# The end of a two-layer encoder kernel: the last two value units by column half, and the final norm on two engines

## The chip, the cores and the metric

The kernel runs on one core of a Trainium2 chip. The metric is the device time of one execution in microseconds (us); the median of three runs is compared. Times in the profile are counted from the first instruction.

## What is computed

The reference is an encoder of two layers over 256 tokens of width 1024, in float32. Each layer adds a token mixer (a gated DeltaNet in layer 0, a Mamba-2 scan in layer 1) and then an expert-retrieval mixer (PEER) to the residual stream, and a norm closes the program:

```python
for i in range(DEPTH):                                   # DEPTH = 2
    x = x + mixer(_rmsnorm(x, norm_mix[i]))
    x = x + _peer(_rmsnorm(x, norm_ffn[i]), ...)
return _rmsnorm(x, norm_final)

def _rmsnorm(x, w):
    y = x * lax.rsqrt(jnp.mean(x * x, axis=-1, keepdims=True) + NORM_EPS)
    return y * w
```

The last step of `_peer` is `y = act @ v_tab`: for each token the weights of 16,384 experts, most of them zero, times a table of 16,384 rows of 1024. This product and the last `_rmsnorm` are what the change touches.

## The kernel before

Tokens lie on the 128 partitions in NT = 2 tiles (t = 0, 1); `x_sb` holds the residual stream as [128, 2, 1024]. The table of values is streamed in P = 128 units of 512 KB through a ring of four buffers. SP loads a unit, ACT rounds each half of it (512 columns) to fp32r into `w_hi` (`split_half`, line 1475), and in this stage DVE subtracts to get the rest into `w_lo` (`rest_of_half`, line 941). `w_hi` and `w_lo` have four slots, so two units. The expert weights of a unit are cut in the same way by DVE into `p_ag_hi` and `p_ag_lo` (`parts`, lines 1430 and 1431), two buffers by the parity of the unit; `parts(i)` waits until PE has used unit i - 2.

PE multiplies in order of the units (`values`, which calls `rows_of`): for each column half hf and each token tile t three matmuls of 128x512 (`part_mm`: hi by hi, hi by lo, lo by hi), all through line 369, into bank 4 + 2t + hf. So a unit is 12 matmuls, and four banks collect the sum over all 128 units. Each half of a unit ends with a signal `half_used`. Units 0 to 3 and 124 to 127 are written out, the others lie in loops.

Behind the last unit:

1. DVE's `residual` (line 949) waits for `half_used` of the last unit's half hf and adds two banks to `x_sb`, then the two of the other half.
2. ACT's `norm_squares(4)` (line 1502) squares and sums each piece of 128x512 when it has been added; it loaded the table for the root before that.
3. DVE's `norm_stats` (lines 901 to 908) makes the mean; ACT takes the root (line 1507); DVE makes `n_rstd`, and multiplies it by -0.5 (line 1465).
4. DVE waits for `last_gain`, the final norm's weight repeated over the partitions (512 KB into ring buffer 0, SP, line 359; SP issues it when `half_used` says that PE has used everything), and scales `x_sb[:, t, :]` by `n_rstd` and `last_gain`, 128x1024 at a time (line 1468).
5. SP stores each tile t behind its scaling (line 362), and waits for both stores.

GpSimd has no work in this stage. Each engine takes its instructions strictly in the written order.

Of the kernel before, what the change touches and what calls it, by code (L numbers as in the profile page):

```python
# [30 lines left out]
ALU = mybir.AluOpType  # L31
# [3 lines left out]
P = 128  # L35
D = 1024
KD = D // P
T = 256
NT = T // P
EPS = 1e-6  # L40
# [71 lines left out]
def hybrid_encoder(nc, a, out):  # L112
    order, at, tables = weight_stream(a)
    ctx = ExitStack()
    with ctx:
# [3 lines left out]
        def sem(name):  # L119
            return ctx.enter_context(nc.semaphore(name))  # L120
# [44 lines left out]
        h_tok = arena[:, 14336:14336 + NT * D].rearrange("p (t d) -> p t d", t=NT)  # L165
        h_junk = arena[:, 18432:18432 + D]
        last_gain = ring[:, 0, :]

        ident = const[:, C_EYE, :]
        upper = const[:, C_UPI, :]  # L170
# [6 lines left out]
        n_ss = tiny(2, NT)  # L177
# [46 lines left out]
        def by_block(v, level):  # L224
# [80 lines left out]
            "squares", "mean", "root", "h", "hT_psum", "hT"))  # L305
        row_hi, row_lo, picks, n_hTlo, oT_lo, keys_loaded, s_wg_loaded = sem("row_hi"), sem("row_lo"), sem("picks"), sem("n_hT_lo"), sem("oT_lo"), sem("keys_loaded"), sem("s_wg_loaded")
        x_added = sem("x_added")
        oT_psum, oT_ready, o_ready = sem("oT_psum"), sem("oT_ready"), sem("o_ready")

        SEM = {s: sem(s) for s in (  # L310
# [3 lines left out]
            "s_gate_ps s_gateb s_gexp s_yg s_zs s_centred s_conved s_silued s_gact s_da s_cum s_cumsb s_nac s_tokps s_toksb s_skip "  # L314
            "s_cbps s_cb s_bc s_floor s_logdt masked s_zraw s_e s_sum s_m s_yps s_y s_ss s_mean s_root "
            "p_q p_sps p_s p_ex p_exd p_key p_Tps p_Tsb p_hot p_hotS p_hotB p_dist p_mapps p_mul p_gelu p_gated p_ag_hi p_ag "
            "finished stored").split()}
        N_SMALL = 11

        block = ctx.enter_context(nc.Block())  # L320
# [2 lines left out]
        @block.sync  # L323
        def _(sp):
            for t in range(NT):
                sp.dma_start(x_sb[:, t, :], a["x"][:, t, :]).then_inc(x_loaded[t], 16)

            def load_unit(n):

                if n >= RING:  # L330
                    sp.wait_ge(lo_ready, 2 * (n - RING + 1))
                sp.dma_start(ring[:, n % RING, :], order[n][1]).then_inc(landed[n % RING], 16)

            def load_tables(lyr):
                n0 = tables[lyr]
                U, V = a["peer_u"][lyr], a["peer_v"][lyr]

                def one(k, table, i, it=0, tiles=0):

                    sp.wait_ge(lo_ready, it * 8 + 2 * (n0 + k - RING + 1))  # L340
                    src = table[bass.ds(it * tiles + i, 1)].rearrange("a p c -> p (a c)") if tiles else table[i]
                    sp.dma_start(ring[:, (n0 + k) % RING, :], src).then_inc(landed[(n0 + k) % RING], 16)

                for base, table in ((0, U), (P, V)):
                    with sp.Fori(0, P // 4) as it:
                        for q in range(4):
                            one(base + q, table, q, it, 4)

            n = 0
            while n < len(order):  # L350
                if order[n] is None:
                    load_tables(0 if n == tables[0] else 1)
                    n += 2 * P
                else:
                    load_unit(n)
                    n += 1

            sp.wait_ge(half_used, 2 * len(order))
            sp.dma_start(last_gain, a["norm_final"].partition_broadcast(P)).then_inc(last_gain_loaded, 16)
            for t in range(NT):  # L360
                sp.wait_ge(SEM["finished"], t + 1)
                sp.dma_start(out[:, t, :], x_sb[:, t, :]).then_inc(SEM["stored"], 16)
            sp.wait_ge(SEM["stored"], 16 * NT)


        @block.tensor
        def _(pe):
# [429 lines left out]
            def values(lyr, i, n, it=0, tiles=0, first=False, last_one=False):  # L797
                pe.wait_ge(SEM["p_ag"], it * tiles + (P * lyr + i + 1))
                rows_of(n, lambda p, t: p_ag[p][:, i % 2, t * P:(t + 1) * P], first, last_one, it, 8)

            def experts(lyr):
                n0 = tables[lyr]
                for i in range(4):
                    hidden(lyr, i, n0 + i)
                with pe.Fori(0, TURN_AT // 4 - 1) as it:
                    for i in range(4, 8):
                        hidden(lyr, i, n0 + i, it, 4)

                pe.wait_ge(SEM["p_key"], lyr + 1)
                mm(PS[7][:, T:T + P], ident, iota)  # L810
                for e in range(2):
                    for t in range(NT):
                        v = flat(p_key[:, e, t * PH:(t + 1) * PH, :], "h k")
                        pe.transpose(PS[6][:, e * T + t * P:e * T + (t + 1) * P], v, ident)
                for t in range(NT):
                    last = pe.transpose(PS[7][:, t * P:(t + 1) * P], flat(p_gate[:, t * PH:(t + 1) * PH, :], "h k"), ident)
                last.then_inc(SEM["p_Tps"], 1)
                with pe.Fori(0, (EARLY - TURN_AT) // 4) as it:
                    for i in range(TURN_AT, TURN_AT + 4):
                        hidden(lyr, i, n0 + i, it, 4)  # L820

                def maps4(it, q, first):

                    if not first:

                        pe.wait_ge(SEM["p_mul"], it * 4 + (64 * lyr + q - 3))
                    pe.wait_ge(SEM["p_hotB"], it * 4 + (64 * lyr + q + 1))
                    for u in range(4):
                        if u < 3:
                            pe.wait_ge(SEM["p_hot"], it * 12 + (3 * T // 4 * lyr + 3 * q + u + 1))  # L830
                        else:
                            pe.wait_ge(SEM["p_hotS"], it * 4 + (T // 4 * lyr + q + 1))
                        o = PS[2 + q][:, u * P:(u + 1) * P]
                        mm(o, p_B[:, q % 2, u, :], p_A[:, 4 * (q % 2) + u, 0, :], True, False)
                        mm(o, p_B[:, q % 2, u, :], p_A[:, 4 * (q % 2) + u, 1, :], False, True).then_inc(SEM["p_mapps"], 1)

                def hidden_and_maps(it, first=False):
                    for q in (0, 2):
                        for i in (EARLY + 1 + q, EARLY + 2 + q):
                            hidden(lyr, i, n0 + i, it, 4)  # L840
                        maps4(it, q, first)
                        maps4(it, q + 1, first)

                hidden(lyr, EARLY, n0 + EARLY)
                hidden_and_maps(0, True)
                with pe.Fori(1, T // 16) as it:
                    hidden_and_maps(it)
                for i in range(EARLY + 1 + T // 4, P):
                    hidden(lyr, i, n0 + i)
                n1 = n0 + P  # L850
                pe.wait_ge(SEM["p_mul"], 64 * (lyr + 1))
                for i in range(4):
                    values(lyr, i, n1 + i, first=i == 0)
                with pe.Fori(0, P // 4 - 2) as it:
                    for i in range(4, 8):
                        values(lyr, i, n1 + i, it, 4)
                for i in range(P - 4, P):
                    values(lyr, i, n1 + i, last_one=i == P - 1)

            pe.wait_ge(const_loaded, 32)  # L860
            turn_h(0)
# [12 lines left out]
        def _(dve):  # L874
# [24 lines left out]
            def norm_stats(i):  # L899
                dve.wait_ge(n_sq, 2 * NT * (i + 1))  # L900
                dve.scalar_tensor_tensor(n_ms, n_ss[:, 0], EPS, n_ss[:, 1], ALU.add, ALU.add).then_inc(n_mean, 1)
                dve.wait_ge(n_mean, i + 1)
                link(dve.reciprocal(n_inv, n_ms))
                dve.wait_ge(n_rooted, i + 1)

                link(dve.tensor_tensor(n_inv, n_inv, n_root, ALU.mult))
                link(dve.tensor_tensor(n_new, n_inv, n_root, ALU.mult))
                link(dve.scalar_tensor_tensor(n_rstd, n_new, 3.0, n_inv, ALU.subtract, ALU.mult))
# [35 lines left out]
            def residual(last_unit):  # L944
                for hf in range(2):
                    dve.wait_ge(half_used, 2 * last_unit + hf + 1)
                    for t in range(NT):
                        v = x_sb[:, t, hf * 512:(hf + 1) * 512]
                        dve.tensor_tensor(v, PS[4 + 2 * t + hf][:, :], v, ALU.add).then_inc(x_added, 1)
# [467 lines left out]
            def experts(lyr):  # L1417
# [28 lines left out]
                for i in range(P - 4, P - 2):  # L1446
                    rest_of_unit(n1 + i + 2)
                    parts(i + 2)
                residual(n3 - 1)

            dve.memset(n_root, 1.0).then_inc(root_primed, 1)
            for t in range(NT):
# [8 lines left out]
            norm(3)  # L1461
            route(1)
            experts(1)
            norm_stats(4)
            link(dve.tensor_scalar(n_rstd, n_rstd, -0.5, None, ALU.mult))
            dve.wait_ge(last_gain_loaded, 16)
            for t in range(NT):
                dve.scalar_tensor_tensor(x_sb[:, t, :], x_sb[:, t, :], n_rstd[:, t:t + 1], last_gain, ALU.mult, ALU.mult
                                         ).then_inc(SEM["finished"], 1)


        @block.scalar
        def _(act):
# [365 lines left out]
            route(1)  # L1839
            experts(1)  # L1840
            norm_squares(4)


        @block.gpsimd
# [175 lines left out]
```

## Time and profile before

| | |
|---|---|
| median of 3 runs | 2133.73 us (2133.16 to 2134.52) |
| the profiled execution, its own time | 2135.4 us |
| its span, first to last instruction | 2133.6 us |
| PE busy in the span | 98% |
| mean granted clock of PE | 0.993 |
| last matmul starts at | 2123.72 us |
| stores of the result, issue to landing | 2.7 us each (512 KB) |

The profiled execution is 1.67 us above the median of the runs. In a timeline row the first number is the start in us from the start of the span, the second the duration, then engine, line, operation, output and inputs, and in brackets how long the engine had been idle and what ended that. "SPq" and "ACTq" are the DMA issues of these engines.

### The profile page before, as it was taken

To read this page: it belongs to the slowest core of one execution; us is meant where nothing else is said; L and a number is where in the kernel's file an instruction comes from. 1 tells how busy PE (TensorE), PEld (TensorE's weight loads), DVE (VectorE), ACT (ScalarE), POOL (GpSimd) and SP (SyncE) were. 2 spreads that over 40 slices of the span, in tenths; PEclk is the share of its full clock that TensorE was granted. 3 is DMA by queue.
4 is the path that set the end of the run, shared out by engine and by line. 5 is a ranking of instruction groups with operands and counts; after the bars stand their busy time and mean duration, and the time that the engine had idled before them with its cause. 6 is when DMAs were issued, how large, how long until landed. Compare 5 with 4: busy or idle time off the path is not lost.

```text
span 2133.6 us, 46218 instructions
## 1 busy us (share of the span) xinstructions
PE 2092.8 (98%) x14444; PEld 1925.4 (90%) x14444; DVE 1482.6 (69%) x3351; ACT 1291.5 (61%) x2613; POOL 1033.2 (48%) x831
## 2 busy tenths in 40 slices
PE   7999999999999999999999999999999999999998
PEld 6989899999999988888899988999999998888886
DVE  4776419947888577777767662399288885777776
ACT  6765455577777544444477775556777774444444
POOL 6751578887777400000066548788877773000000
PEclk9999999999999999999999999999999999999999
DMA  5520255555454666666645226455544556666664
GB/s 167 168 66 15 92 166 170 185 169 166 151 155 156 192 194 192 194 190 194 196 134 163 82 89 185 154 184 177 179 151 154 157 157 188 193 192 195 189 195 148
DMA packets 94162, 343.68 MB, mean 161 GB/s; under 512 B 10720, under 2 KB 10784, under 8 KB 93696
## 3 DMA queue, kind: packets, MB, share of 16 engines
q1 hardware_dynamic: 92880, 338.21, 51.3%
q0 software_dynamic: 912, 4.07, 0.7%
q8 instruction: 48, 0.79, 0.1%
q10 hardware_dynamic: 288, 0.34, 0.1%
q14 instruction: 34, 0.28, 0.0%
HBM read 341.53 MB, written 1.05 MB: 161 GB/s over the span
## 4 chain that ended last, share of the span: by engine, by line
PE 84%; POOL 8%; issue 4%; ACT 2%; DVE 1%; DMA 1%; POOLq 0%; DVEq 0%; ACTq 0%
PE bank L369 82%; POOL w_lo L1867 8%; DMA small<-in_ssd_d 0%; PE bank L541 0%; ACT w_hi L1475 0%; ACT arena L1475 0%; PE bank L394 0%; DVE arena L1039 0%; PE bank L463 0%; PE bank L753 0%; DMA ring<-in_norm_final 0%; POOL small L1860 0%; PE bank L623 0%; DVE arena L1067 0%; PE bank L638 0%
## 5 line engine op out<-in xcount | busy, mean ns | idle before, releaser
L1867 POOL TENSOR_TENSOR w_lo<-ring,w_hi 128x512 fp32r<-128x512 f32 x744 | 947.6, 1298 | 621.3 <-ACT w_hi L1475 605.9
L1475 ACT ACTIVATE w_hi<-ring 128x512 fp32r<-128x512 f32 x1280 | 801.0, 629 | 516.3 <-PE bank L369 507.5
L369 PE MATMUL bank<-hT_hi,w_hi 128*128 128x256 f32 x2688 | 771.1, 287 | 5.8 <-POOL w_lo L1867 3.6
L369 PE MATMUL bank<-hT_lo,w_hi 128*128 128x256 f32 x2688 | 760.9, 283 | 0.0
L369 PE MATMUL bank<-hT_hi,w_lo 128*128 128x256 f32 x2688 | 760.7, 283 | 0.0
L369 PEld LDWEIGHTS bank<-hT_hi,w_hi 128*128 128x128 f32 x2688 | 515.6, 192 | 11.2 <-POOL w_lo L1867 6.2
L369 PEld LDWEIGHTS bank<-hT_lo,w_hi 128*128 128x128 f32 x2688 | 516.1, 192 | 0.1
L369 PEld LDWEIGHTS bank<-hT_hi,w_lo 128*128 128x128 f32 x2688 | 515.9, 192 | 0.0
L941 DVE TENSOR_TENSOR w_lo<-ring,w_hi 128x512 fp32r<-128x512 f32 x536 | 378.0, 705 | 197.1 <-ACT w_hi L1475 191.6
L369 PE MATMUL bank<-w_hi,p_ag_hi 128*128 128x512 f32 x1024 | 398.4, 389 | 0.0
L369 PE MATMUL bank<-w_lo,p_ag_hi 128*128 128x512 f32 x1024 | 398.4, 389 | 0.0
L369 PE MATMUL bank<-w_hi,p_ag_lo 128*128 128x512 f32 x1024 | 398.3, 389 | 0.0
L369 PEld LDWEIGHTS bank<-w_hi,p_ag_hi 128*128 128x128 f32 x1024 | 192.2, 188 | 40.1
L369 PEld LDWEIGHTS bank<-w_lo,p_ag_hi 128*128 128x128 f32 x1024 | 192.2, 188 | 39.8
L369 PEld LDWEIGHTS bank<-w_hi,p_ag_lo 128*128 128x128 f32 x1024 | 192.2, 188 | 39.6
L1370 DVE SCALAR_TENSOR_TENSOR p_A<-bank,work 128x256 f16<-128x256 f32 x384 | 162.2, 478 | 34.6 <-PE bank L369 22.3
L369 PE MATMUL bank<-arena 128*128 128x128 f32 (+2 forms) x1072 | 134.4, 279 | 7.6 <-ACT arena L1475 3.8
L369 PEld LDWEIGHTS bank<-arena 128*128 128x128 f32 x1072 | 130.1, 194 | 11.2 <-issue 3.0
L968 DVE SCALAR_TENSOR_TENSOR arena<-bank,small,arena 128x254 f32<-128x254 f32 x192 | 92.5, 482 | 47.2 <-ACT arena L1475 42.0
L1431 DVE TENSOR_TENSOR p_ag_lo<-arena,p_ag_hi 128x256 fp32r<-128x256 f32 x256 | 110.7, 433 | 8.9
L1391 DVE TENSOR_TENSOR arena<-bank,arena 128x256 f32 (+1 forms) x130 | 54.5, 419 | 64.7 <-ACT bank L1774 42.2
L1383 DVE SCALAR_TENSOR_TENSOR arena<-bank,arena 128x512 f32 (+1 forms) x128 | 87.8, 686 | 8.3 <-DVE arena L1383 2.2
(259 smaller groups left out, 2041.9 us busy)
## 6 DMA issues: line engine op xcount, KB each, us to landing
ring<-in_peer_u SPq DMA_DIRECT2D x256, 512.0 KB, 3.5
ring<-in_peer_v SPq DMA_DIRECT2D x256, 512.0 KB, 3.7
ring<-in_peer_wq SPq DMA_DIRECT2D x32, 512.0 KB, 3.5
ring<-in_gdn_qkv SPq DMA_DIRECT2D x24, 512.0 KB, 3.6
ring<-in_ssd_xbc SPq DMA_DIRECT2D x24, 512.0 KB, 3.6
ring<-in_ssd_z SPq DMA_DIRECT2D x16, 512.0 KB, 3.4
ring<-in_ssd_out SPq DMA_DIRECT2D x16, 512.0 KB, 3.5
ring<-in_gdn_z SPq DMA_DIRECT2D x8, 512.0 KB, 3.5
```

What stands on the lines that cost most here:

```text
L369: return pe.matmul(o, w, r, start=first, stop=last)
L941: dve.tensor_tensor(w_part[1][:, s, :], ring[:, n % RING, hf * 512:(hf + 1) * 512], w_part[0][:, s, :].bitcast(F32), ALU.subtract).then_in ...
L968: ins = dve.scalar_tensor_tensor(o, bank[:, lo + s:hi + s], taps[:, tile, j:j + 1], o, ALU.mult, ALU.add)
L1370: dve.scalar_tensor_tensor(p_A[:, 4 * (q % 2) + u], lane, p_T[:, 0, tok], p_T[:, 2:4, tok].to_broadcast([P, 2, P]), ALU.is_equal, ALU.mult ...
L1383: dve.scalar_tensor_tensor(v, PS[2 + q % 4][:, :].rearrange("p (t i) -> p i t", t=4), 1.0 / GATE_SCALE, v, ALU.mult, ALU.mult).then_inc(SE ...
L1391: dve.tensor_tensor(row, PS[i % 2][:, 0:T], row, ALU.mult).then_inc(SEM["p_gated"], 1)
L1431: dve.tensor_tensor(p_ag[1][:, i % 2, :], v, p_ag[0][:, i % 2, :].bitcast(F32), ALU.subtract).then_inc(SEM["p_ag"], 1)
L1475: return act.activation(o, i, ACT.Copy, scale=scale)
L1867: pool.tensor_tensor(w_part[1][:, s, :], ring[:, n % RING, hf * 512:(hf + 1) * 512], w_part[0][:, s, :].bitcast(F32), ALU.subtract).then_i ...
```

## The change

The last two value units of layer 1 are computed by column half: both units' first halves, then both units' second halves, so that two banks are finished before the last 12 matmuls. PE waits for the weights (`p_ag`) of both units ahead of that. Each bank has a signal of its own (`sum_done`). The load of the norm's weight waits for `lo_ready` (all `w_lo` written) in place of `half_used`. DVE multiplies the weight by -0.5 first, adds the banks, and writes x times weight (`gained`, in columns of `arena` that are free by then) for three of the four pieces ahead of the root. The scaling by `n_rstd` is then done in pieces of 128x512: two on DVE, two on ACT, each with a store of 256 KB, two from SP and two from ACT.

```diff
+        gained = arena[:, 0:NT * D].rearrange("p (t d) -> p t d", t=NT)
+        sum_done, gained_ready, last_rstd = sem("sum_done"), sem("gained_ready"), sem("last_rstd")
@@ SP
-            sp.wait_ge(half_used, 2 * len(order))
+            sp.wait_ge(lo_ready, 2 * len(order))
             sp.dma_start(last_gain, a["norm_final"].partition_broadcast(P)).then_inc(last_gain_loaded, 16)
-            for t in range(NT):
-                sp.wait_ge(SEM["finished"], t + 1)
-                sp.dma_start(out[:, t, :], x_sb[:, t, :]).then_inc(SEM["stored"], 16)
-            sp.wait_ge(SEM["stored"], 16 * NT)
+            for t in (1, 0):
+                sp.wait_ge(SEM["finished"], 2 - t)
+                sp.dma_start(out[:, t, D // 2:], x_sb[:, t, D // 2:]).then_inc(SEM["stored"], 16)
+            sp.wait_ge(SEM["stored"], 16 * 2 * NT)
@@ PE, end of experts(lyr)
-                for i in range(P - 4, P):
-                    values(lyr, i, n1 + i, last_one=i == P - 1)
+                if lyr == 0:
+                    for i in range(P - 4, P):
+                        values(lyr, i, n1 + i, last_one=i == P - 1)
+                    return
+                for i in range(P - 4, P - 2):
+                    values(lyr, i, n1 + i)
+                pe.wait_ge(SEM["p_ag"], P * (lyr + 1))
+                for hf in range(2):
+                    for i in (P - 2, P - 1):
+                        s = half(n1 + i, hf)
+                        for t in range(NT):
+                            last = part_mm(PS[4 + 2 * t + hf][:, :], lambda p: p_ag[p][:, i % 2, t * P:(t + 1) * P],
+                                           lambda p: w_part[p][:, s, :], False, i == P - 1)
+                            if i == P - 1:
+                                last.then_inc(sum_done, 1)
@@ DVE
-                residual(n3 - 1)
+                if lyr == 0:
+                    residual(n3 - 1)
+            def last_norm():
+                def halves(hf, t):
+                    return x_sb[:, t, hf * 512:(hf + 1) * 512], gained[:, t, hf * 512:(hf + 1) * 512], last_gain[:, hf * 512:(hf + 1) * 512]
+                def add(hf, t):
+                    dve.wait_ge(sum_done, 2 * hf + t + 1)
+                    x, _, _ = halves(hf, t)
+                    dve.tensor_tensor(x, PS[4 + 2 * t + hf][:, :], x, ALU.add).then_inc(x_added, 1)
+                def gain(hf, t):
+                    x, xg, g = halves(hf, t)
+                    dve.wait_ge(x_added, 12 + 2 * hf + t + 1)
+                    dve.tensor_tensor(xg, x, g, ALU.mult).then_inc(gained_ready, 1)
+                dve.wait_ge(last_gain_loaded, 16)
+                link(dve.tensor_scalar(last_gain, last_gain, -0.5, None, ALU.mult))
+                add(0, 0)
+                add(0, 1)
+                gain(0, 0)
+                gain(0, 1)
+                add(1, 0)
+                add(1, 1)
+                gain(1, 0)
+                dve.wait_ge(n_sq, 2 * NT * 5)
+                dve.scalar_tensor_tensor(n_ms, n_ss[:, 0], EPS, n_ss[:, 1], ALU.add, ALU.add).then_inc(n_mean, 1)
+                dve.wait_ge(n_mean, 5)
+                link(dve.reciprocal(n_inv, n_ms))
+                dve.wait_ge(n_rooted, 5)
+                link(dve.tensor_tensor(n_inv, n_inv, n_root, ALU.mult))
+                link(dve.tensor_tensor(n_new, n_inv, n_root, ALU.mult))
+                dve.scalar_tensor_tensor(n_rstd, n_new, 3.0, n_inv, ALU.subtract, ALU.mult).then_inc(last_rstd, 1)
+                dve.wait_ge(last_rstd, 1)
+                x, _, g = halves(1, 1)
+                dve.scalar_tensor_tensor(x, x, n_rstd[:, 1:2], g, ALU.mult, ALU.mult).then_inc(SEM["finished"], 1)
+                x, xg, _ = halves(1, 0)
+                dve.wait_ge(gained_ready, 3)
+                dve.tensor_scalar(x, xg, n_rstd[:, 0:1], None, ALU.mult).then_inc(SEM["finished"], 1)
-            norm_stats(4)
-            link(dve.tensor_scalar(n_rstd, n_rstd, -0.5, None, ALU.mult))
-            dve.wait_ge(last_gain_loaded, 16)
-            for t in range(NT):
-                dve.scalar_tensor_tensor(x_sb[:, t, :], x_sb[:, t, :], n_rstd[:, t:t + 1], last_gain, ALU.mult, ALU.mult
-                                         ).then_inc(SEM["finished"], 1)
+            last_norm()
@@ ACT, behind norm_squares(4)
+            act.wait_ge(gained_ready, 2)
+            act.wait_ge(last_rstd, 1)
+            for t in range(NT):
+                copy(x_sb[:, t, 0:D // 2], gained[:, t, 0:D // 2], n_rstd[:, t:t + 1]).then_inc(SEM["scaled"], 1)
+                act.wait_ge(SEM["scaled"], t + 1)
+                act.dma_start(out[:, t, 0:D // 2], x_sb[:, t, 0:D // 2]).then_inc(SEM["stored"], 16)
```

## Rows read from the trace of the kernel before

**Rows 1.** The page's first line.

```profile
span 2133.6 us, 46218 instructions
```

**Rows 2.** Chain that ended last, 2095 us to the end: start, us, what.

```profile
2094.87 29.25 PE bank L369 x129
...
2124.14 3.69 DMA ring<-in_norm_final
...
2127.95 1.28 DVE x_sb L1468
2129.23 1.20 DVEq L115
```

**Rows 3.** Timeline of PE: the first and the last matmul of the last two units (24).

```profile
2118.51 0.39 PE L369 MATMUL bank<-w_hi,p_ag_hi 128*128 128x512 f32 x1
...
2123.72 0.39 PE L369 MATMUL bank<-w_hi,p_ag_lo 128*128 128x512 f32 x1
```

**Rows 4.** Timelines of DVE in short windows, 2119 us to the scaling.

```profile
2119.38 0.69 DVE L941 TENSOR_TENSOR w_lo<-ring,w_hi 128x512 fp32r<-128x512 f32 x1 [0.61 <-ACT w_hi L1475]
...
2120.31 0.42 DVE L1431 TENSOR_TENSOR p_ag_lo<-arena,p_ag_hi 128x256 fp32r<-128x256 f32 x1
...
2122.79 1.29 DVE L949 TENSOR_TENSOR x_sb<-bank,x_sb 128x512 f32<-128x512 f32 x2 [2.06 <-PE bank L369]
...
2124.15 1.29 DVE L949 TENSOR_TENSOR x_sb<-bank,x_sb 128x512 f32<-128x512 f32 x2
...
2126.30 0.16 DVE L901 SCALAR_TENSOR_TENSOR small<-small 128x2 f32<-128x2 f32 x1 [0.86 <-ACT arena L1502]
...
2127.45 0.17 DVE L1465 TENSOR_SCALAR small<-small 128x2 f32<-128x2 f32 x1
```

**Rows 5.** Timeline of ACT: the last square, and the root.

```profile
2125.57 0.61 ACT L1502 ACTIVATE arena<-x_sb 128x512 f32<-128x512 f32 x1
...
2126.56 0.20 ACT L1507 ACTIVATE small<-small 128x2 f32<-128x2 f32 x1 [0.29 <-DVE small L901]
```

**Rows 6.** Timeline of SP: its last issues.

```profile
2124.14 0.34 SPq L359 DMA_DIRECT2D ring<-in_norm_final  x1
2129.26 1.54 SPq L362 DMA_DIRECT2D out<-x_sb  x2
```

**Rows 7.** Groups by line and shape: count | busy us, mean ns | idle before.

```profile
L954 DVE TENSOR_SCALAR p_ag_lo<-const 128x128 fp32r<-128x128 f32 x2 | 0.4, 216 | 0.0
...
L1430 DVE CAST p_ag_hi<-arena 128x256 fp32r x248 | 71.0, 286 | 0.0
...
L915 DVE TENSOR_SCALAR arena<-x_sb,small 128x256 f32<-128x256 f32 x32 | 8.8, 347 | 0.1
...
L1475 ACT ACTIVATE arena<-bank,small 128x256 f32<-128x256 f32 x48 | 22.5, 469 | 23.6 <-PE bank L369 23.6
...
L1475 ACT ACTIVATE arena<-bank 128x256 f32<-128x256 f32 x32 | 12.3, 383 | 24.2 <-PE bank L369 24.2
```

**Rows 8.** Timeline of PE at two earlier stalls, and matmuls of 128x512 behind one.

```profile
125.17 1.29 PE L369 MATMUL bank<-arena 128*128 128x128 f32 x8 [2.64 <-ACT arena L1475]
...
1256.16 1.97 PE L369 MATMUL bank<-arena 128*128 128x64 f32 x8 [2.24 <-DVE arena L1208]
...
1264.81 0.63 PE L369 MATMUL bank<-w_lo,hT_hi 128*128 128x512 f32 x1
1265.24 0.63 PE L369 MATMUL bank<-w_hi,hT_lo 128*128 128x512 f32 x1
```

**Rows 9.** Windows: us, busy (count) of PE, PEld, DVE, ACT, POOL; PEclk; DMA share, GB/s.

```profile
126.00:129.40 3.40, 3.40 (x15) 3.11 (x14) 2.12 (x8) 1.20 (x5) 0.60 (x1) 0.50 0.75 263
...
1256.20:1266.00 9.80, 8.21 (x26) 6.77 (x27) 7.53 (x19) 7.32 (x14) 0.15 (x1) 0.50 0.18 54
```

**Rows 10.** The same view inside the two stores of the result.

```profile
2130.50:2131.50 1.00, 0.00 (x0) 0.00 (x0) 0.00 (x0) 0.00 (x0) 0.00 (x0) 0.50 1.01 406
```

**Rows 11.** Timeline of ACT: a DMA issue on ACT's own queue.

```profile
0.75 0.41 ACTq L1829 DMA_DIRECT2D const<-in_const  x1
```

More of the change, by code:

```diff
@@ L316, in hybrid_encoder @@
             "p_q p_sps p_s p_ex p_exd p_key p_Tps p_Tsb p_hot p_hotS p_hotB p_dist p_mapps p_mul p_gelu p_gated p_ag_hi p_ag "
-            "finished stored").split()}
+            "finished scaled stored").split()}
         N_SMALL = 11
```

## The prediction

> **What bounds the kernel now.** I read the page's first line, then the chain of waits that ended last, then the timelines of the last 15 us engine by engine, since the change touches nothing ahead of them. The span is 2133.6 us [rows 1]; the chain runs on PE up to the last matmul, then over the load of the norm's weight, two scalings and the last store [rows 2]. So PE sets the time up to 2124.11 (the last matmul starts at 2123.72 and takes 0.39), and its 24 last matmuls start (2123.72 - 2118.51) / 23 = 0.2265 us apart [rows 3].
>
> Behind that lies a tail of 9.5 us. DVE adds the banks, two operations 0.60 apart (1.29 - 0.69), twice, to 2124.15 + 1.29 = 2125.44; the mean starts at 2126.30, which is 0.86 after the last add, and the operation behind `n_rstd` starts 1.15 later, at 2127.45 [rows 4]. The scaling could start at about 2127.65 and starts at 2127.95 because the weight lands late [rows 2, 4]: the load was issued at 2124.14 and DVE goes on 3.81 later [rows 2, 6]. The stores are issued at 2129.26 and 2129.26 + 1.54 - 0.34 = 2130.46 [rows 6], and each lands 2.7 after its issue (the table), the last at 2133.16; 0.44 more closes the span. The reader is to see that 9.5 us is all that the tail can give, and that the change also places two new things in front of it.
>
> **Step 1: a wait on PE.** PE may begin unit 126 only when the weights of unit 127 are ready. These are written by DVE from 2120.31 to 2120.73 [rows 4], and cannot be earlier: they wait for the last `w_lo`, which waits for ACT, which waits for PE's unit 125. Unit 126 started at 2118.51 [rows 3]; now it starts at about 2120.8. Behind the waiting instruction are all 24 last matmuls. At the same pitch the four banks are finished by matmuls 9, 12, 21 and 24, at 2120.8 + 8, 11, 20 or 23 x 0.2265 + 0.39 = 2123.0, 2123.7, 2125.7 and 2126.4. So PE ends 2.3 us later than before.
>
> **Step 2: the load moves forward.** The last `w_lo` is written at 2119.38 + 0.69 = 2120.07 [rows 4], so SP issues at 2120.1 in place of 2124.14. It has one issue and nothing else behind it. With the same 3.81 DVE can go on at 2123.91. This removes the late landing ahead of the scaling, but the load is now the first thing for which DVE waits, and everything stands behind it, the adds too. Before, DVE added at 2122.79 with no weight there.
>
> **Step 3: DVE's queue from 2123.91.** The weight times -0.5, 128x1024 in SBUF with an immediate: the trace has 128 columns at 0.216 and a cast of 256 at 0.286 [rows 7], so 0.55 ns a column, and 0.286 + 768 x 0.00055 = 0.71. Upper bound: the 1024-column scaling with two inputs, 1.28 [rows 2]. I take 0.71, the same kind of operation. With 0.04 for the link the first add starts at 2124.66, though its bank has been ready since 2123.0. Then, 0.60 apart as the adds [rows 4]: add, add, gain, gain, add, add start at 2124.66, 2125.26, 2125.86, 2126.46, 2127.06 and 2127.66; the last ends at 2128.35. The last two need their banks at 2125.7 and 2126.4, so the PE stall of 2.3 us is covered by 1.3 us at both places. If that cover were gone (no load to wait for) the last add would start at 2126.45. Bound: if the operations with a wait between them don't overlap, 0.69 in place of 0.60 for five steps, +0.45.
>
> **Step 4: to `n_rstd`.** As before: 0.86 to the mean, 2129.21; the third gain product (2128.26 to 2128.95) lies beside the square. Then 1.15, and one operation of 0.20 (the factor -0.5) is gone from the path: scaling starts on DVE at 2130.36, against 2127.95.
>
> **Step 5: scaling and stores.** DVE: 128x512 with two inputs, 0.69, then SP issues at 2131.08; the second starts at 2130.96 and takes, by the pointer form, 0.347 + 256 x 0.00055 = 0.48 [rows 7], issue 2131.47. ACT: begins 0.10 behind DVE's small result as the root did [rows 4, 5], 2130.42; a piece of 128x512 takes 0.61 [rows 5] and a pointer for the scale adds 0.469 - 0.383 = 0.09 [rows 7], 0.72 rounded up; the first store is issued at 2131.17, which holds ACT for 0.41 [rows 11], and the second copy ends at 2132.30, issue 2132.33. No table load: the root and the copy stand behind each other in the earlier norms without one. Before, from the first issue (2129.26) to the last landing (2133.16) it took 3.90, and in the middle the DMA engines were fully busy at 406 GB/s [rows 10]; 1.05 MB at that rate is 2.6 us of it. The bytes are the same, so from the first issue at 2131.08 again 3.90: 2134.98. The other limit, the last issue plus a whole 2.7, gives 2135.03. With 0.44 the span is 2135.45. The change brings the stores' first issue from 1.31 behind the scaling's start to 0.72; that is its gain there. Bounds: 256 KB lands up to 0.5 faster than 512 KB, or two queues disturb each other by as much.
>
> The Trainium skill (DMA: Bandwidth & Descriptors, section Bandwidth, measured for loads issued by GpSimd) speaks against cutting transfers: it asks for 1 MiB in one, and gives 341 GB/s for that size and far less for 64 KB. The trace's stores of 512 KB already move 406 GB/s [rows 10], so I hold to the row; by the page's 341 the stores would take some 0.5 us more, an estimate.
>
> **Sum of the steps.** 2135.45 - 2133.6 = +1.85 us: load and queue on DVE put the last add 2.9 later (2127.66 against 2124.75), of which 0.50 comes back ahead of the scaling (the factor and the late weight) and 0.55 at the stores.
>
> **Step 6: the clock.** PE is idle for about 2.1 us (2118.7 to 2120.8). After an idle time of 2.64 us, and after one of 2.24 us [rows 8], the granted clock was 0.50, that is 1.2 GHz, for 3.4 us in one case and for 9.8 us in the other [rows 9]. At that level 128x512 matmuls start 0.43 apart (1264.81 to 1265.24) [rows 8] against 0.2265. A low stretch of 3.4 us costs 3.4 x (1 - 0.2265 / 0.43) = 1.6 us: the banks are finished at 2127.3 and 2128.0 at the latest, past the cover of 1.3 us, and the last add starts at 2128.05 in place of 2127.66. That is +0.4, at most. Since the nearest stall in length (2.24) lost the clock, I take it: **+2.2 us**.
>
> The Trainium skill (TensorE: Matmul & The Clock Gate, HAM oscillation) warns of longer gaps in the matmul stream than this one; taken by that rule the clock would stay at 2.4 GHz and the sum would be +1.85, which is the first rival's time.
>
> The profiled execution took 2135.4 and would take 2137.6; the median of the runs is 1.67 lower, so 2133.73 + 2.2 = 2135.9.
>
> **Rivals.**
> (a) The stall is too short to cost clock: 2133.73 + 1.85 = 2135.6. For it: 2.1 is shorter than both stalls seen. Against it: only 0.1 shorter than one. Chance 0.27.
> (b) The load lands sooner, as the stores do with 2.7 rather than 3.7. Then DVE's queue begins 1.0 earlier, the adds are still behind one another, and PE's cover shrinks to 0.3; with the clock kept, 2133.73 + 0.85 = 2134.6. The intended effect in full, weight there in time and no stall, would be PE's end at 2124.11, last add at 2124.15, scaling 2126.85, span 2132.0, that is 2132.1; but the order of the waits leaves no room for it. Chance of both together 0.13.
> (c) Slower by over 0.2%: the low clock does not end after 3.4 us but stays through the 24 matmuls, as it stayed for 9.8 us behind the 2.24 us stall [rows 9]. Then 24 x 0.43 = 10.3 us of matmuls end at 2131.3, the last add starts 3.7 later than in step 3, and the time is 2133.73 + 1.85 + 3.7 = 2139.3. It decides the sign once the clock is low for some 8 us. Against it: in that stretch PE was busy for only 8.2 of 9.8 us with short matmuls, and here it would be dense. Chance 0.07.
>
> **The numbers.** A change within 0.2% (4.3 us) is about what cannot be told from none here, and the runs lie 1.4 us apart themselves. Forecast 0.51, (a) 0.27, (b) 0.13, (c) 0.07, and 0.02 for what is not seen. The first three are all within 0.2%: same 0.90, slower 0.08 (case (c) and a part of the rest), faster 0.02. Range: the low end is (b) less 0.5 for stores and runs, 2134.1; the high end the forecast with the multiply at its upper bound (+0.57), no overlap (+0.45), the stores (+0.5) and 0.6 for the runs, 2138.0.
>
> **What the changed profile would show.** Unit 126's first matmul at 2120.8 with an idle time of 2.1 to 2.3 us released by DVE `p_ag_lo`; the weight's load issued at 2120.1, DVE released by that DMA at 2123.9, and no idle time in its queue up to the fifth operation; the multiply at 0.7; a granted clock under 1 behind the stall, or not; the mean at 2129.2 to 2129.6; four stores issued within 1.3 us; the chain through the load and DVE in place of PE. Wrong would make it: adds that start with the banks at 2123.0 (the load is not in the way), a stall on fetching instructions in the new straight-line code, a table load ahead of ACT's copies, or a low clock to the end.

## The result and the profile after

Over 22 runs each the median is 2136.96 us with the change and 2134.02 before; the ratio is 1.0012, 95% interval 1.0006 to 1.0017, so about 2.5 us (1.3 to 3.6) slower; the two medians by themselves are 2.94 apart. The forecast was +2.2 us, a time of 2135.9.

The profiled execution of the changed kernel has a span of 2133.5 us, no longer than the one before. This is no contradiction: everything ahead of the change varies from one execution to the next, in the profiles below by up to 5.5 us. So I use a **tail** that leaves it out: from the start of the last matmul of unit 125 (the one in front of the last 24) to the end of the span. Before, that matmul started one pitch ahead of unit 126 [rows 3], at 2118.28, and the tail is 2133.6 - 2118.28 = 15.32 us. With the change it starts at 2116.30 and the tail is 17.20; in a second profile of the same kernel it is 17.58. A tail is read from one profile, and the span is printed to 0.1 us, so it is good to 0.05. All times below that carry a plus sign count from that matmul.

PE, the changed kernel's timeline (the last matmul of unit 125, the first of unit 126, the last of all):

```profile
2116.30 0.39 PE L371 MATMUL bank<-w_hi,p_ag_lo 128*128 128x512 f32 x1
2118.80 0.50 PE L371 MATMUL bank<-w_hi,p_ag_hi 128*128 128x512 f32 x1 [2.11 <-DVE p_ag_lo L1446]
...
2124.14 0.39 PE L371 MATMUL bank<-w_hi,p_ag_lo 128*128 128x512 f32 x1
```

The stall is there, 2.11 us, released by the weights of unit 127. PE ends at +8.2 in place of +5.8 [rows 3].

DVE, the same kernel's timeline:

```profile
2118.32 0.42 DVE L1446 TENSOR_TENSOR p_ag_lo<-arena,p_ag_hi 128x256 fp32r<-128x256 f32 x1
2121.44 0.69 DVE L1483 TENSOR_SCALAR ring<-ring 128x1024 f32<-128x1024 f32 x1 [2.70 <-DMA ring<-in_norm_final]
2122.17 1.29 DVE L1475 TENSOR_TENSOR x_sb<-bank,x_sb 128x512 f32<-128x512 f32 x2
2123.38 1.28 DVE L1480 TENSOR_TENSOR arena<-x_sb,ring 128x512 f32<-128x512 f32 x2
2124.58 1.28 DVE L1475 TENSOR_TENSOR x_sb<-bank,x_sb 128x512 f32<-128x512 f32 x2
2125.78 0.68 DVE L1480 TENSOR_TENSOR arena<-x_sb,ring 128x512 f32<-128x512 f32 x1
2126.72 0.16 DVE L1492 SCALAR_TENSOR_TENSOR small<-small 128x2 f32<-128x2 f32 x1 [0.27 <-ACT arena L1552]
...
2127.87 0.75 DVE L1501 SCALAR_TENSOR_TENSOR x_sb<-x_sb,small,ring 128x512 f32<-128x512 f32 x1
2128.54 0.48 DVE L1504 TENSOR_SCALAR x_sb<-arena,small 128x512 f32<-128x512 f32 x1
```

The first bracket is where the time goes: DVE stands idle for 2.70 us until the weight has landed, and behind the multiply seven operations then follow each other 0.60 apart with no bracket between them. The rows of before begin their adds with a wait for PE [rows 4]; these no longer wait for PE at all. The mean starts at +10.42, against +8.02 before.

The issues of ACT and SP, from their timelines:

```profile
2127.93 0.72 ACT L1525 ACTIVATE x_sb<-arena,small 128x512 f32<-128x512 f32 x1 [0.75 <-DVE small L1498]
2128.68 0.37 ACTq L1897 DMA_DIRECT2D out<-x_sb  x1
2129.09 0.72 ACT L1525 ACTIVATE x_sb<-arena,small 128x512 f32<-128x512 f32 x1 [0.44 <-ACT x_sb L1525]
2129.84 0.34 ACTq L1897 DMA_DIRECT2D out<-x_sb  x1
```

```profile
2118.11 0.34 SPq L361 DMA_DIRECT2D ring<-in_norm_final  x1
2128.65 0.83 SPq L364 DMA_DIRECT2D out<-x_sb  x2
```

And the chain that ended last, in its piece across the change:

```profile
2117.39 0.70 DVE w_lo L956
2118.09 0.02 issue
2118.11 3.31 DMA ring<-in_norm_final
2121.42 0.02 issue
2121.44 0.70 DVE ring L1483
```

Before, the chain was on PE up to the last matmul [rows 2]. Now it leaves PE ahead of the last two units and goes over ACT's last `w_hi`, the last `w_lo`, the load and DVE.

### The profile page after: what moved, and what is told of

It reads as the page before. It is cut to its first block, busy times and chain, and to the rows that moved or that the text cites. A ratio compares the mean times of both kernels' runs of the same rounds, so it can differ in the third digit from the quotient of the medians.

```text
span 2133.5 us, 46225 instructions
## 1 busy us (share of the span) xinstructions
PE 2092.2 (98%) x14444; PEld 1924.0 (90%) x14444; DVE 1483.4 (70%) x3354; ACT 1293.0 (61%) x2615; POOL 1033.4 (48%) x831
## 3 DMA queue, kind: packets, MB, share of 16 engines
HBM read 341.53 MB, written 1.05 MB: 161 GB/s over the span
## 4 chain that ended last, share of the span: by engine, by line
PE 83%; POOL 8%; issue 4%; ACT 2%; DVE 1%; DMA 1%; POOLq 0%; ACTq 0%; DVEq 0%
PE bank L371 82%; POOL w_lo L1923 8%; DMA small<-in_ssd_d 0%; ACT w_hi L1525 0%; PE bank L543 0%; ACT arena L1525 0%; DVE arena L1054 0%; PE bank L396 0%; PE bank L465 0%; PE bank L755 0%; POOL small L1916 0%; PE bank L625 0%; DMA ring<-in_norm_final 0%; DVE arena L1082 0%; PE bank L640 0%
```

## The experiments

Ten more kernels were run, and the changed kernel a second time. The ratio is to the kernel before on the same chip, with its 95% interval (11 runs against 21 or 33; 22 against 22 in the row of the changed kernel). A difference of 1 us is within these intervals, so the verdicts rest on the tails, each of one execution.

| kernel | tail, us | load issue to DVE | ratio |
|---|---|---|---|
| before | 15.32 | 3.81 | |
| changed | 17.20 | 3.33 | 1.0012 (1.0006 to 1.0017) |
| changed, second profile | 17.58 | 3.76 | 1.0011 (1.0002 to 1.0020) |
| order_back | 17.42 | 3.61 | 1.0013 (1.0004 to 1.0023) |
| early_load | 16.52 | | 1.0011 (1.0002 to 1.0020) |
| both | 15.19 | | 1.0003 (0.9994 to 1.0012) |
| load_only | 14.97 | | 1.0000 (0.9991 to 1.0009) |
| pool_gain | 15.01 | | 1.0001 (0.9992 to 1.0010) |
| two_stores | 14.59 | | 0.9999 (0.9990 to 1.0008) |
| warm | 17.43 | 3.60 | 1.0011 (1.0002 to 1.0020) |
| best_pool | 13.80 | | 0.9995 (0.9986 to 1.0004) |
| best_dve | 13.75 | | 0.9996 (0.9987 to 1.0005) |
| long_stall | 22.24 | 3.76 | one run, 2140.42 us |

### The old order of the units (order_back)

```diff
-                for i in range(P - 4, P - 2):
+                for i in range(P - 4, P - 1):
                     values(lyr, i, n1 + i)
                 pe.wait_ge(SEM["p_ag"], P * (lyr + 1))
                 for hf in range(2):
-                    for i in (P - 2, P - 1):
+                    for i in (P - 1,):
```

> The changed kernel with the value units in their old order (unit 126 whole, then unit 127), so that PE waits for the weights of unit 127 only where it needs them; signals per bank and all the rest stay changed. Measure: from the start of unit 125's last matmul to the end of the span, 15.32 us before the change and 17.20 with it. Theory (the late load and DVE's queue behind it set the end, the stall of PE lies under that cover): the stall of 2.1 us is gone and the measure stays at 17.2, within 0.1. Rival (the stall itself is what costs): 17.2 - 2.3 = 14.9.

17.42. PE runs through and has its last bank 2.4 us sooner, and nothing comes of it. PE's last matmul and DVE's multiply, from the timelines of this kernel:

```profile
2124.22 0.39 PE L371 MATMUL bank<-w_hi,p_ag_lo 128*128 128x512 f32 x1
```

```profile
2124.20 0.69 DVE L1483 TENSOR_SCALAR ring<-ring 128x1024 f32<-128x1024 f32 x1 [2.97 <-DMA ring<-in_norm_final]
```

All banks are finished before DVE can begin with its first add. The tail lies 0.22 above 17.20, outside the 0.1 that was expected, and the load accounts for that: 3.61 us from issue to DVE here, 3.33 there. The tail less this time is 13.81 here, 13.87 and 13.82 in the two profiles of the changed kernel. The rival falls.

### The load taken out of the way (early_load)

```diff
-        last_gain = ring[:, 0, :]
+        last_gain = arena[:, 2048:3072]
@@ SP
-            sp.wait_ge(lo_ready, 2 * len(order))
-            sp.dma_start(last_gain, a["norm_final"].partition_broadcast(P)).then_inc(last_gain_loaded, 16)
@@ GpSimd, at its end
+            pool.wait_ge(SEM["p_ag"], P + 16)
+            pool.dma_start(last_gain, a["norm_final"].partition_broadcast(P)).then_inc(last_gain_loaded, 16)
```

> The changed kernel with the norm's weight loaded by GpSimd, long before the end, into columns of arena that are free by then; order of the units and DVE's queue as changed. Theory: DVE no longer waits for the load, the multiply by -0.5 is hidden, and the banks that PE finishes late after its stall become the bound; the last add starts with the last bank, 0.6 us earlier, so 17.2 - 0.6 = 16.6. If the stall cost nothing at all: the last add 2.0 us earlier, 15.2. If the load had not been the bound: 17.2.

16.52, as the theory had it. The rows of DVE show what took the load's place:

```profile
2121.34 0.69 DVE L1481 TENSOR_SCALAR arena<-arena 128x1024 f32<-128x1024 f32 x1
2123.91 1.30 DVE L1473 TENSOR_TENSOR x_sb<-bank,x_sb 128x512 f32<-128x512 f32 x2 [1.89 <-PE bank L369]
```

The multiply runs as soon as the last weights are cut, and DVE then waits 1.89 us for PE, whose 24 matmuls begin 2.49 behind unit 125's last. The stall had been covered; with the cover gone it costs.

### Both (both)

The two edits together.

> Both edits: old order of the units and the early load. Theory: neither the load nor the stall is there; DVE's queue (add, add, gain product, gain product, add, add) starts with the first bank and the two products stand ahead of the last two adds, so the last add starts 0.45 later than in the kernel before; 17.2 - 2.0 = 15.2 and thus equal to the kernel before within 0.2 us. If the early products, the halved scaling and the four stores brought what they could: 14.3.

15.19. Beside early_load this gives the price of the stall, 16.52 - 15.19 = 1.33 us, once the load is out of the way (less than the stall's 2.27, since without the stall the products on DVE still delay the last add to +6.92, behind PE's end at +5.8); beside order_back it gives the price of the load on the path, 17.42 - 15.19 = 2.23. What is left of the change then, with the weight there in time, the signals per bank, the products ahead of the root, the scaling on two engines and the four stores, is worth 15.32 - 15.19 = 0.13 us, hardly more than the rounding of two tails.

### The load's new wait alone (load_only)

```diff
-            sp.wait_ge(half_used, 2 * len(order))
+            sp.wait_ge(lo_ready, 2 * len(order))
```

> The kernel before with one edit: the load of the norm's weight waits for lo_ready in place of half_used. Theory: it is issued 4.0 us earlier and there DVE waits for it only at the scaling, so the 0.3 us of waiting goes: 15.32 - 0.3 = 15.0. Rival (the load's transfer disturbs something at the end of the stream): 15.3 or more.

14.97. The edited wait by itself takes 0.35 off the kernel before, where DVE needs the weight only at the scaling. In the changed kernel the same load is on the path because DVE's first operation reads it.

### The products on GpSimd (pool_gain)

```diff
@@ DVE
                 add(0, 0)
                 add(0, 1)
-                gain(0, 0)
-                gain(0, 1)
                 add(1, 0)
                 add(1, 1)
-                gain(1, 0)
@@ GpSimd, behind its load
+            for nth, (hf, t) in enumerate(((0, 0), (0, 1), (1, 0))):
+                c = slice(hf * 512, (hf + 1) * 512)
+                pool.wait_ge(x_added, 12 + nth + 1)
+                pool.tensor_tensor(gained[:, t, c], x_sb[:, t, c], last_gain[:, c], ALU.mult).then_inc(gained_ready, 1)
```

> As both (old order of the units, early load), and the three products of x and weight are made by GpSimd, so that DVE's four adds follow each other. Theory: the last add starts with the last bank, 1.0 us earlier than in both, and GpSimd's three products (1.3 us each) end just before the root's result: 15.2 - 1.0 = 14.2, that is 1.1 us less than the kernel before. Rival: GpSimd's products are late (over 1.3 us each) or slow DVE down, 14.7 or more.

15.01: a miss, and on the side of the rival. The adds do follow each other and the mean starts at +7.41, 1.05 earlier than in both, but it takes 1.02 us where it took 0.16. DVE's and GpSimd's rows of this kernel:

```profile
2128.40 1.02 DVE L1483 SCALAR_TENSOR_TENSOR small<-small 128x2 f32<-128x2 f32 x1 [0.85 <-ACT arena L1543]
```

```profile
2125.67 3.74 POOL L2015 TENSOR_TENSOR arena<-x_sb,arena 128x512 f32<-128x512 f32 x3 [306.02 <-DVE x_sb L1474]
```

GpSimd's three products end at 2125.67 + 3.74 = 2129.41, and DVE's operation on 128x2 ends at 2128.40 + 1.02 = 2129.42. It was held until GpSimd had finished. By the Trainium skill (SBUF — State Buffer, Who interferes with whom) a DVE instruction with two inputs in SBUF contends with a GpSimd instruction that reads SBUF, and the port that they share is an exclusive lock; the rows agree, though DVE's instruction is only 128x2.

### Two stores in place of four (two_stores)

```diff
             for t in (1, 0):
                 sp.wait_ge(SEM["finished"], 2 - t)
-                sp.dma_start(out[:, t, D // 2:], x_sb[:, t, D // 2:]).then_inc(SEM["stored"], 16)
+                sp.wait_ge(SEM["scaled"], 2 - t)
+                sp.dma_start(out[:, t, :], x_sb[:, t, :]).then_inc(SEM["stored"], 16)
@@ ACT: tiles in the order 1, 0; its two issues and the wait between them are gone
```

> As pool_gain, with two stores of 512 KB from SP, a tile each when its two pieces are scaled, in place of four of 256 KB from SP and ACT. In the changed kernel it took 4.4 us from the first issue to the last landing, in the kernel before 3.9. Theory (the cut stores and the issues on ACT between its copies cost 0.5): ACT's second copy is 0.4 earlier and the stores end 0.4 earlier, 14.2 - 0.4 = 13.8. Rival (the smaller stores start sooner and pay for themselves): 14.2 or more.

14.59, so 0.42 less than pool_gain; the expected 13.8 had pool_gain's 14.2 under it and missed by the same held mean. From the first issue to the end of the span it is 2134.4 - 2130.09 = 4.31 us here, 4.81 in pool_gain, 4.80 in both and 4.85 in the changed kernel. With two stores the DMA engines move 406 GB/s, as before the change [rows 10], and with four 381 to 387:

```profile
2131.00:2132.00 1.00, 0.00 (x0) 0.00 (x0) 0.00 (x0) 0.00 (x0) 0.00 (x0) 0.50 1.01 406
```

```profile
2130.00:2131.00 1.00, 0.00 (x0) 0.00 (x0) 0.00 (x0) 0.00 (x0) 0.00 (x0) 0.50 1.04 381
2131.00:2132.00 1.00, 0.00 (x0) 0.00 (x0) 0.00 (x0) 0.00 (x0) 0.00 (x0) 0.50 1.03 387
```

(The first is two_stores, the second the changed kernel: windows with the DMA engines full, columns as in [rows 9], so the last figure is GB/s.) The Trainium skill (DMA: Bandwidth & Descriptors, Issuing engines are not separate DMA queues) says that a second issuing engine brings no bandwidth; the rates agree. The rate explains only a part: 1.05 MB take 2.58 us at 406 GB/s and 2.73 at 384. The rest lies behind the data, whose end by these windows is 0.9 us ahead of the span's end in two_stores and about 1.2 in the changed kernel. That the last of the four is issued late, 1.19 behind the first, is not the cause: before the change the second was issued 1.20 behind the first, and the end came 4.34 behind that. The edit changes the size of the transfers and the second queue at once, so which of them costs the 0.5 us stays open.

### The clock (warm, a second profile, long_stall)

```diff
                     values(lyr, i, n1 + i)
+                for e in range(9):
+                    mm(PS[0][:, :], hT[0][:, 0, 0:P], hT[0][:, 0:2, :])
                 pe.wait_ge(SEM["p_ag"], P * (lyr + 1))
```

> The changed kernel with nine matmuls of 128x512 into an unused bank in front of PE's wait for the last weights, so that PE is busy for 2.0 us of its stall. Theory (in some executions the stall costs the clock and then up to 0.4 us): a profile shows the full clock up to the end and 17.2, and the median of the runs is up to 0.4 us below that of the changed kernel, most of its upper group gone. Rival (clock is not lost in any run): the same median.

> The changed kernel itself once more beside these, for a second profile and for the runs on the same chip. Theory: 17.2 if the clock is kept behind the stall, up to 17.6 if it is lost. Rival: the same whatever the clock does.

17.43 and 17.58, medians of 2138.26 and 2138.54: no difference that these runs can tell. In both, in the first profile of the changed kernel and in early_load the granted clock was 1.0 in every window of 1 us through the last 24 matmuls, and these started over 5.34 or 5.35 us (5.21 in order_back and both). Windows of the first profile, the stall's end and the start and end of the 24 (the granted clock is the third figure from the end):

```profile
2118.00:2119.00 1.00, 0.20 (x1) 0.20 (x2) 0.71 (x3) 0.86 (x2) 0.00 (x0) 1.00 0.00 0
2119.00:2120.00 1.00, 1.00 (x5) 0.82 (x5) 0.00 (x0) 0.00 (x0) 0.00 (x0) 1.00 0.81 311
...
2124.00:2125.00 1.00, 0.53 (x3) 0.11 (x1) 1.00 (x3) 0.23 (x2) 0.00 (x0) 1.00 0.00 0
```

The longer tail of the second profile is the load again, 3.76 against 3.33. So keeping PE busy had nothing to repair in these profiles; the clock of the executions without a profile is not known to this detail.

```diff
                 pe.wait_ge(SEM["p_ag"], P * (lyr + 1))
+                pe.wait_ge(last_gain_loaded, 16)
```

> The changed kernel, with PE waiting in front of its last 24 matmuls for the landing of the norm's weight too, so that it stands still for about 5 us instead of 2.1. It prices the step on the clock that the changed kernel did not show. Theory (a longer stall costs the clock, for one low stretch): granted clock 0.5 behind the stall, the 24 matmuls start over 5.2 + 1.6 = 6.8 us in place of 5.3, or over 10.1 if it stays low; the banks set the end, and the measure rises from 17.2 to 20 to 24. Rival (the clock is kept at the end of the program whatever the stall): 5.3 us, and a measure of 19.

22.24, with PE idle for 5.25 us. Its windows across the restart at 2122.00:

```profile
2118.00:2120.00 2.00, 0.00 (x0) 0.00 (x0) 0.77 (x3) 0.92 (x2) 0.00 (x0) 1.00 0.36 133
2120.00:2122.00 2.00, 0.00 (x1) 0.03 (x1) 0.07 (x1) 0.00 (x0) 0.00 (x0) 0.69 0.44 129
2122.00:2124.00 2.00, 2.00 (x5) 1.61 (x6) 0.62 (x1) 0.00 (x0) 0.00 (x0) 0.50 0.00 0
2124.00:2126.00 2.00, 2.00 (x7) 1.52 (x6) 0.00 (x0) 0.00 (x0) 0.00 (x0) 0.50 0.00 0
2126.00:2128.00 2.00, 2.00 (x7) 1.60 (x6) 1.20 (x2) 0.72 (x2) 0.00 (x0) 0.60 0.00 0
2128.00:2130.00 2.00, 2.00 (x11) 1.58 (x9) 1.71 (x4) 0.72 (x2) 0.00 (x0) 1.00 0.00 0
```

The clock fell to 1.2 GHz during the idle time and came back in the window that ends at 2128. The 24 matmuls started over 7.93 us, 2.6 more than with the full clock behind a stall and 1.1 more than the 6.8 that was expected: the low clock lasted longer than the 3.4 us of the forecast, over the first twelve of the 24. The mechanism of the forecast exists at this place; a stall of 2.1 us did not set it off.

### Two versions without the faults (best_pool, best_dve)

best_pool is two_stores with only the first two products on GpSimd. best_dve has no product on GpSimd:

```diff
@@ DVE (old order of the units, early load)
                 add(0, 0)
                 add(0, 1)
-                gain(0, 0)
-                gain(0, 1)
                 add(1, 0)
                 add(1, 1)
-                gain(1, 0)
+                gain(0, 0)
...
+                for hf, t in ((1, 0), (0, 1), (1, 1)):
+                    x, _, g = halves(hf, t)
+                    dve.scalar_tensor_tensor(x, x, n_rstd[:, t:t + 1], g, ALU.mult, ALU.mult).then_inc(SEM["finished"], 1)
@@ ACT scales piece (0, 0) alone; SP stores tile 0 and then tile 1, 512 KB each
```

> As two_stores, but GpSimd makes only the two products that ACT scales; DVE scales its two pieces with the weight in the same operation. In two_stores the mean on DVE took 1.02 us in place of 0.16 while GpSimd's third product ran. Theory (GpSimd and DVE share something, and the third product held DVE's small operation back): the two products end 0.2 us before the mean, which takes 0.16 again; 14.59 - 0.9 = 13.7 from unit 125's last matmul to the end. Rival (the mean was held by something else, such as the wait for the squares): 14.6.

> No product on GpSimd, one product on DVE in the gap between its last add and the mean; ACT scales one piece, DVE three with the weight in the same operation, two stores of 512 KB from SP (tile 0 when ACT's piece and DVE's first are done). Old order of the units, early load. Theory: the mean at 8.0 behind unit 125's last matmul as in the kernel before, scaling at 9.2, first store at 9.95, second at 11.2, end at 14.3. Rival (the product delays the mean, or DVE's three pieces make the second store late): 14.8 or more.

13.80 (13.7 expected) and 13.75. In best_pool the mean takes 0.16 again, and GpSimd has ended at 2120.18 + 2.51 = 2122.69:

```profile
2122.91 0.16 DVE L1484 SCALAR_TENSOR_TENSOR small<-small 128x2 f32<-128x2 f32 x1 [0.85 <-ACT arena L1543]
```

```profile
2120.18 2.51 POOL L2013 TENSOR_TENSOR arena<-x_sb,arena 128x512 f32<-128x512 f32 x2 [306.02 <-DVE x_sb L1475]
```

Since GpSimd is done by then, this settles what held it in pool_gain. best_dve came out 0.55 under its expectation: I had let its mean start at +8.0 as before, and it starts at +7.41, because a signal per bank lets DVE begin its adds one bank earlier (+3.89 against +4.51). The product then fits between the last add and the mean:

```profile
2120.14 2.66 DVE L1475 TENSOR_TENSOR x_sb<-bank,x_sb 128x512 f32<-128x512 f32 x4 [0.84 <-PE bank L371]
2122.72 0.68 DVE L1480 TENSOR_TENSOR arena<-x_sb,arena 128x512 f32<-128x512 f32 x1
2123.66 0.16 DVE L1490 SCALAR_TENSOR_TENSOR small<-small 128x2 f32<-128x2 f32 x1 [0.25 <-ACT arena L1548]
```

Against before the tail is 1.57 shorter: 0.61 by the signals, 0.50 by the early load and the factor taken out of the path, 0.44 because the first store is issued 0.87 behind the scaling's start in place of 1.31. In whole runs that is 0.9996 (0.9987 to 1.0005): in keeping with 1.6 us, and not told apart from none.

## Why the prediction was right, and where a step failed

The sign and the cause came out. The size came out too, but partly by luck: the +2.2 holds 0.4 for a clock that was not lost and lacks 0.5 that the stores took, and these nearly cancel. By its steps, with times from unit 125's last matmul:

- **Step 1, the stall.** Forecast 2.3 us behind the natural start, measured 2.27 (+2.50 against +0.23), and hidden: order_back shows that it costs nothing, early_load and both that it costs 1.33 without the load.
- **Step 2, the load as DVE's first wait.** Issued at +1.81, as forecast (2120.1 - 2118.28 = +1.82). The 3.81 to DVE was 3.33 in one profile and 3.76 in the other, with 3.60, 3.61 and 3.76 in three kernels beside them. One reading of a load is good to about half a us, and here half a us goes straight into the time. Rival (b), 1.0 sooner, did not come.
- **Step 3, DVE's queue.** Multiply 0.69 (0.71), six operations 0.60 apart (0.60), last add at +8.88 with the load of 3.33 (+9.38 with 3.81). Right.
- **Step 4, to `n_rstd`.** 0.85 to the mean and 1.15 to the scaling (0.86 and 1.15), and the factor is gone from the path. Right.
- **Step 5, the stores.** Copies on ACT of 0.72, operations on DVE of 0.75 and 0.48, first issue 0.78 behind the scaling's start (0.72). The term that was mis-sized is the 3.90 from the first issue to the last landing, which by 4.85 - 0.44 is 4.41. The text had put equal bytes at an equal rate; the rate was 5% lower and the landing behind the data longer. The upper bound (+0.5) had it. In the first profile the load was 0.5 shorter and the stores 0.5 longer, so the sum of 1.85 was met by 1.88 through two errors that cancel; with the second profile's load it is 2.26.
- **Step 6, the clock.** This step failed. It took the clock for lost after 2.1 us because it had been lost after 2.24, and added up to 0.4. In no profile of the stall was it lost. On this step rival (a) was right. The rows shown of before had stalls of 2.24 and 2.64 us and none shorter, so they could not show what a shorter one does; the term should have stood as 0 to 0.4, with nothing to choose between its ends. Where the clock was lost, in long_stall, it cost 2.6 us of matmuls and not the 1.6 of the forecast, and it came back with half of the 24 still to run; so rival (c), low to the end, was not seen even behind 5.25 us.

The measured +2.5 us (1.3 to 3.6) cannot tell +1.85 from +2.2; the tails do.

## What to carry to other kernels

An earlier issue of a load is a gain only where its first reader stands; look what the reader's engine has queued behind that wait. Here the earlier issue was worth 0.35 us where the weight's first reader was the scaling. In the changed kernel the multiply by -0.5 put the first reader in front of the adds, and the load, though issued earlier than before, cost over 2 us against one that had landed long before. That the multiply's place alone would cure this, with the load where it is, is argued and not shown: no run moved it behind the adds. Where a change is smaller than the scatter of whole executions, measure from the last event that it can't have moved, in each profile, and keep the ratio of the runs for the sign.

## What the hardware showed that I had not expected

- A DVE operation on 128x2 took 1.02 us in place of 0.16 while a GpSimd product was under way. The four adds, which have one input in PSUM, took 2.73 us for all beside GpSimd's products, against 2.66 without.
- PE's clock outlived an idle time of 2.1 us in three profiles and was lost after 2.24 us earlier in the kernel before [rows 8]. What PE had done around these idle times differs, and what decides was not tried. The fall does not have to come in the idle time: in the kernel before, behind the 2.64 us, the clock was still full in the first window below, in which PE was already at work for 0.82 us, and 0.50 in the next; in long_stall it fell before PE began again.

```profile
125.00:126.00 1.00, 0.82 (x7) 0.86 (x8) 0.00 (x0) 1.00 (x5) 1.00 (x2) 1.00 0.85 123
126.00:127.00 1.00, 1.00 (x5) 0.91 (x4) 0.44 (x2) 0.06 (x1) 0.60 (x1) 0.50 0.95 389
```

- Four stores of 256 KB over two queues took 0.5 us longer than two of 512 KB over one, and the full DMA engines moved 381 to 387 GB/s in place of 406.
- The start of unit 125's last matmul lay between 2115.5 and 2121.0 us in the profiles, though no kernel changed anything ahead of it but the one early load of the weight (both of these ends are kernels with it; without it the range is 2116.3 to 2120.6).
